# Running products and sums of the carry ahead of the passage, odd norm products of the own tiles on VectorE, and casts of the second layer at three places of a tile

### Which function is being tuned?

```python
for l in range(DEPTH):
    h = h + 0.5 * (1.0 + g1) * _swiglu(_ada_norm(h, norm_ffn1[l], sh1, sc1), ...)
    u = _ada_norm(h, norm_mix[l], sh2, sc2)
    h = h + (1.0 + g2) * _token_mix(u, positions, ...)
    h = h + 0.5 * (1.0 + g3) * _swiglu(_ada_norm(h, norm_ffn2[l], sh3, sc3), ...)

def step(hstate, inp):
    st, dec = inp
    return hstate * dec[..., None, None] + st, hstate
_, h_in = lax.scan(step, h0, (jnp.moveaxis(states, 1, 0), jnp.moveaxis(chunk_decay, -1, 0)))
y_off = jnp.einsum('bclgn,bcgrpn,bgrcl->bclgrp', cc, h_in, jnp.exp(cs))

y = y_fwd + y_bwd + xs * d_skip.reshape(SSD_GROUPS, SSD_HEADS_PER_GROUP)[:, :, None]
y = y.reshape(b_, s_, SSD_WIDTH) * jax.nn.silu(z)
y_ssd = _rms(y) * ssd_norm_w
y_attn = _window_attention(q, k, v, sink_logit)
return jnp.concatenate([y_ssd, y_attn], axis=-1) @ w_out
```

### What was edited?

1. The carry's products and sums of chunks 1 to 6 are made ahead, on POOL (carry_sum), as running products of the decays and running sums of the states, so that one product and one sum with hb give the state of any of them. The part of the sums in the output of chunks 3 to 6 (yb_ahead, y_ahead, sum_copy) is added ahead too. In the passage all four chunks use one hbb, and one carry(6) replaces carries 0 to 6.
2. The attention of the first four chunks lies at other steps; that of chunk 6, and the last product of chunk 5, go into the passage's last part, first().
3. The second norm of the last far tile is one piece of eight.
4. For tiles that come next among the own tiles, norm products 1, 3, 5 and 7 are made by DVE (by_rstd_odd) instead of POOL.
5. The casts of the second layer's weights are issued at three places of a tile (9, 13, 17) instead of four (1, 6, 11, 16).

```diff
-        att = {0: ((3, 0), None, None), 1: ((3, 1), None, None), 2: ((3, 2), None, None), 3: ((4, 0), 3, None), 4: ((4, 1), None, 3), 5: ((4, 2), None, None),
-               8: ((5, 0), 4, None), 10: ((5, 1), None, 4), 12: ((5, 2), None, None), 14: ((6, 0), 5, None), 16: ((6, 1), None, 5), 18: ((6, 2), None, None),
-               20: (None, 6, None), 23: (None, None, 6)}
+        att = {0: ((3, 0), None, None), 1: ((3, 1), None, None), 2: ((3, 2), None, None), 6: ((4, 0), 3, None), 8: ((4, 1), None, 3), 10: ((4, 2), None, None),
+               12: ((5, 0), 4, None), 14: ((5, 1), None, 4), 16: ((5, 2), None, None)}
+
+        sums_at = {n + 5: n for n in range(1, 7)}; ahead_at = {n + 10: n for n in NF}
...
# PE
+            def yb_ahead(n):
+                b = bank(("yb", ("S", n))); q.wait_ge(*ssd_at(n)); q.wait_ge(*s_hbc.at(("S", n))); ct_ = ssd_of(n)[0]
+                for g in range(2):
+                    m = e.matmul(ps[b][:, g * 256:(g + 1) * 256], ct_[:, g, :], hbb[:, g * 256:(g + 1) * 256], start=True, stop=True)
...
             def first():
-                for n in NF:
-                    yb(n); step_now[0] += 1.0
-                    if n > 3: y_tr(n - 1)
-                y_tr(6); q.wait_ge(*s_yma.at(6))
+                for n in NF: yb(n)
+                attention((6, 0), 5, None); attention((6, 1), None, 5); step_now[0] += 1.0
+                y_tr(3); attention((6, 2), None, None); step_now[0] += 1.0
+                y_tr(4); step_now[0] += 1.0
+                attention(None, 6, None); y_tr(5); step_now[0] += 1.0
+                attention(None, None, 6); y_tr(6); q.wait_ge(*s_yma.at(6))
...
# ACT
-                        affine("B", i, 1, u2, (range(3), range(3, 6), (6, 7))[s - 2])
+                        affine("B", i, 1, u2, ((range(8), (), ()) if i == LASTF else (range(3), range(3, 6), (6, 7)))[s - 2])
...
+            def sum_copy(n):
+                q.wait_ge(*s_cmb.at(n - 1))
+                if n > 3: q.wait_ge(*s_bo.at(("S", n - 1)))
+                e.activation(out=hbb, in_=carry_of(n - 1)[1], func=AF.Copy).then_inc(*s_hbc.tick(("S", n)))
...
             def first():
                 hb_copy(2)
-                for n in NF:
-                    hb_copy(n); y_square(n)
-                    if n > 3: ymT_out(NT1, n - 1)
-                ymT_out(NT1, 6)
+                attention((6, 0), 5, None); y_square(3)
+                attention((6, 1), None, 5); y_square(4)
+                hb_copy(6); ymT_out(NT1, 3); attention((6, 2), None, None); y_square(5)
+                ymT_out(NT1, 4); y_square(6); ymT_out(NT1, 5)
+                attention(None, None, 6); ymT_out(NT1, 6)
...
# DVE
-                    if i == LASTF and 2 <= s < 5: by_rstd("B", i, (range(3), range(3, 6), (6, 7))[s - 2])
+                    if i == LASTF and s == 2: by_rstd("B", i, range(8))
...
+            def by_rstd_odd(i, kc):
+                q.wait_ge(*s_rsA.at(i)); q.wait_ge(*s_un.at(scaled[nth["A", i, kc] - 2]))
+                e.tensor_tensor(out=nt[nth["A", i, kc] % 2], in0=xa[XB[i]][:, kc, :], in1=rstd, op=ALU.mult).then_inc(*s_ntd.tick(("A", i, kc)))
...
-            def carry(n):
-                eb, sb = carry_of(n)
-                q.wait_ge(*carry_at(n))
-                step(e.tensor_tensor(out=heads(hb2), in0=heads(hb), in1=bc(eb[:, 8:16], 2, 64), op=ALU.mult))
-                e.tensor_tensor(out=hb, in0=hb2, in1=sb, op=ALU.add).then_inc(*s_hb0.tick(n)); q.wait_ge(*s_hb0.at(n))
+            def y_ahead(n):
+                eb = carry_of(n)[0]; yp = ssd_of(n)[1]
+                q.wait_ge(*s_bo.at(("S", n))); q.wait_ge(*carry_at(n)); q.wait_ge(*ssd_at(n))
+                step(e.tensor_tensor(out=heads(scrd), in0=heads(ps[where["yb", ("S", n)]][:, 0:512]), in1=bc(eb[:, 0:8], 2, 64), op=ALU.mult))
+                e.tensor_tensor(out=yp, in0=scrd, in1=yp, op=ALU.add).then_inc(*s_yt.tick(("S", n)))
+                q.wait_ge(*s_yt.at(("S", n)))
 
             def first():
-                for n in range(3): carry(n)
-                for n in NF:
-                    y_add(n); y_gate(n)
-                    if n == 3: mod_vec(3, 5, 9)
-                    else: y_norm(n - 1)
-                y_norm(6)
+                y_add(3); y_gate(3)
+                attention((6, 0), 5, None)
+                y_add(4); y_gate(4); mod_vec(3, 5, 9); y_norm(3)
+                y_add(5); y_gate(5); y_norm(4); attention((6, 2), None, None)
+                y_add(6); y_gate(6); y_norm(5)
+                attention(None, 6, None); y_norm(6)
                 for m in range(8): resid(NT1, m)
                 by_rstd("A", NT1, range(8))
...
                     if i < NT1 and m == 5: fold(s_rqB, i, 0, sqB, s_fqB)
+                    if coming in split and 2 <= m < 6: by_rstd_odd(coming, 2 * m - 3)
                     ffn_sum(i, m, m % 4, 0 if i < NT1 else 2)
...
# POOL
+            def carry_sum(n):
+                eb0, sb0 = carry_of(n - 1); eb, sb = carry_of(n)
+                q.wait_ge(*carry_at(n - 1)); q.wait_ge(*carry_at(n)); q.wait_ge(*nt_at(("B", LASTF, 7)))
+                if n > 2: step(e.tensor_tensor(out=Fy[:, n - 3, :], in0=eb[:, 0:8], in1=eb0[:, 8:16], op=ALU.mult))
+                step(e.tensor_tensor(out=heads(rstd), in0=heads(sb0), in1=bc(eb[:, 8:16], 2, 64), op=ALU.mult))
+                step(e.tensor_tensor(out=eb[:, 8:16], in0=eb[:, 8:16], in1=eb0[:, 8:16], op=ALU.mult))
+                e.tensor_tensor(out=sb, in0=rstd, in1=sb, op=ALU.add).then_inc(*s_cmb.tick(n)); q.wait_ge(*s_cmb.at(n))
...
-                    if 1 < i < NT1 and f in (1, 6, 11, 16):
+                    if 1 < i < NT1 and f in (9, 13, 17):
                         cast, k = next(second, (None, None))
...
-                    if coming < NT1 and 2 <= m < 6: by_rstd("A", coming, rstd, (2 * m - 4, 2 * m - 3))
+                    if coming < NT1 and 2 <= m < 6: by_rstd("A", coming, rstd, (2 * m - 4,) if coming in split else (2 * m - 4, 2 * m - 3))
```

More of the change, by code:

```diff
@@ L218, in build @@
         PT = [[T(f"PT{g}{b}", [512], BF16) for b in range(3)] for g in range(2)]
-        den = T("den", [8]); hbb = T("hbb", [512], BF16)
+        den = T("den", [8]); hbb = T("hbb", [512], BF16); Fy = T("Fy", [4, 8])
         e2.close(); e1.close()
@@ L279, in build @@
         s_ntf = sig("x_rstd_first", [k for k in scaled if k[:2] in on_dve] + [("B", JO, kc) for kc in range(8)])
-        s_nt = sig("x_rstd", [k for k in scaled if k[:2] not in between + on_dve]); s_un = sig("u_kc", scaled)
+        split = [SEQ[pos[i] + 1] for i in range(1, NT3 + 1)]; by_dve = lambda k: k[0] == "A" and k[1] in split and k[2] % 2 == 1
+        s_ntd = sig("x_rstd_odd", [k for k in scaled if by_dve(k)], s_dgs)
+        s_nt = sig("x_rstd", [k for k in scaled if k[:2] not in between + on_dve and not by_dve(k)]); s_un = sig("u_kc", scaled)
         ki_ = [(i, k) for i in TI for k in range(1 if is_far(i) else 4)]
@@ L308, in build @@
         s_yta = sig("attn_tr", NF, s_yo); s_yma = sig("attn_T", NF, s_hfb)
-        nt_at = lambda k: (s_nt0 if k[:2] in between else s_ntf if k[:2] in on_dve else s_nt).at(k)
-        hb_at = lambda n: (s_hb0 if n < 3 else s_hb).at(n)
+        nt_at = lambda k: (s_nt0 if k[:2] in between else s_ntf if k[:2] in on_dve else s_ntd if by_dve(k) else s_nt).at(k)
+        hb_at = lambda n: s_hbf.at(NH + 3) if n == 2 else s_hb.at(n)
         pm_at = lambda k: (s_pm0 if k[0] < 7 else s_pm).at(k)
@@ L320, in build @@
         s_la = [dsig(f"att_in{p}", [(n, j) for n in N3Y if n % 2 == p for j in range(3)]) for p in range(2)]
-        s_bo = sig("yb_mm", N3Y, s_kv); s_yt = sig("y_sum", N3Y, s_d1); s_yg = sig("y_gated", N3Y, s_da); s_ys = sig("y_normed", N3Y, s_tab)
-        s_hb0 = sig("hb_first", range(3), s_hf); s_hb = sig("hb", range(3, NH + 3)); s_hbc = sig("hbb", range(2, NH + 3), s_kve); s_gz = sig("gss_zero", N3Y); s_gs = sig("y_squares", N3Y, s_xe); s_gr = sig("y_rstd", N3Y, s_hist)
+        s_bo = sig("yb_mm", [("S", n) for n in NF] + list(N3Y), s_kv); s_yt = sig("y_sum", [("S", n) for n in NF] + list(N3Y), s_d1); s_yg = sig("y_gated", N3Y, s_da); s_ys = sig("y_normed", N3Y, s_tab)
+        s_cmb = sig("carry_sums", range(1, 7), s_iota); s_hb = sig("hb", range(6, NH + 3)); s_hbc = sig("hbb", [("S", n) for n in NF] + [2] + list(range(6, NH + 3)), s_kve); s_gz = sig("gss_zero", N3Y); s_gs = sig("y_squares", N3Y, s_xe); s_gr = sig("y_rstd", N3Y, s_hist)
         s_sc = sig("score_mm", sco, s_seg); s_pt = sig("prob", sco, s_ex); s_pm = sig("prob_in", [k for k in sco if k[2] != 1 and k[0] > 6]); s_pv = sig("pv_mm", hv, s_y); s_ya = sig("attn_out", hv, s_m)
@@ L510, in pre @@
                     if i == LASTF and s in att and s >= 6: attention(*att[s])
+                    if i == LASTF and s in ahead_at: yb_ahead(ahead_at[s])
                     if i == LASTF and 18 <= s < 20 + NB:
@@ L534, in yb @@
                 b = bank(("yb", n))
-                q.wait_ge(*ssd_at(n)); q.wait_ge(*s_hbc.at(n - 1)); ct_ = ssd_of(n)[0]
```

(36 more changed lines are left out.)

### What did one profiled run look like?

How to read it: one execution, slowest core, us unless ns; L and a number is a source line. 1 busy time by engine, 2 the same in 40 slices (tenths; PEclk the granted TensorE clock), 3 DMA queues, 4 the chain that set the end, 5 groups by cost and what they waited for, 6 DMA issues and landing times.

```text
span 3861.0 us, 60584 instructions; the slowest of 8 cores (3797.6 to 3861.0 us)
## 1 busy us (share of the span) xinstructions
PE 3623.3 (94%) x19651; PEld 1758.5 (46%) x20024; DVE 1754.3 (45%) x2878; ACT 1586.6 (41%) x2460; POOL 1044.3 (27%) x1224
## 2 busy tenths in 40 slices
PE   4999999999999999999999999996699999999999
PEld 2444545454454544454444444443244444444444
DVE  4324445454444543354354563554545445444442
ACT  3124455554545544555434344425333333333420
POOL 1011426161634433444212112200223113113200
PEclk9999999999999988999999999997799999999999
DMA  9997575756757574756564555453356556646644
GB/s 191 194 193 208 181 205 153 217 170 186 197 166 209 167 195 133 199 168 192 158 193 153 169 166 167 148 166 85 112 152 225 178 160 213 192 148 204 205 142 160
DMA packets 295522, 677.81 MB, mean 176 GB/s; under 512 B 78992, under 2 KB 118544, under 8 KB 294832
## 3 DMA queue, kind: packets, MB, share of 16 engines
q1 hardware_dynamic: 253552, 551.78, 45.3%
q0 software_dynamic: 16752, 61.71, 10.4%
q10 hardware_dynamic: 24912, 60.44, 5.0%
HBM read 650.33 MB, written 105.30 MB: 196 GB/s over the span
## 4 chain that ended last, share of the span: by engine, by line
PE 76%; DMA 7%; DVE 6%; issue 4%; POOL 4%; ACT 3%; DVEq 0%; ACTq 0%; SPq 0%; POOLq 0%
PE ps L669 19%; PE ps L664 19%; PE ps L681 16%; PE ps L416 5%; PE ps L574 3%; DMA wgs<-wgb 3%; PE ps L423 2%; PE ps L440 2%; PE ps L638 2%; PE ps L623 2%; PE ps L619 1%; POOL nt L1365 1%; DVE acc L1070 1%; PE ps L386 1%; DMA wds<-wdb 1%
## 5 line engine op out<-in xcount | busy, mean ns | idle before, releaser
L664 PE MATMUL ps<-u,wgs 128*128 128x512 bf16 x3743 | 908.0, 382 | 31.8 <-DMA wgs<-wgb 16.6
L669 PE MATMUL ps<-u,wus 128*128 128x512 bf16 x3820 | 921.5, 382 | 10.3 <-DMA wus<-wub 7.4
L681 PE MATMUL ps<-h,wds 128*128 128x512 bf16 x3765 | 874.6, 383 | 18.4 <-DMA wds<-wdb 10.6
L1314 DVE SCALAR_TENSOR_TENSOR th<-th,ps 128x512 f32<-128x512 f32 x528 | 362.2, 686 | 790.7 <-ACT th L988 693.2
L669 PEld LDWEIGHTS ps<-u,wus 128*128 128x128 bf16 x3872 | 380.9, 98 | 473.5 <-issue 34.6
L664 PEld LDWEIGHTS ps<-u,wgs 128*128 128x128 bf16 x3872 | 369.0, 98 | 461.2 <-issue 71.1
L681 PEld LDWEIGHTS ps<-h,wds 128*128 128x128 bf16 x3872 | 375.5, 99 | 445.5 <-issue 46.4
L988 ACT ACTIVATE th<-ps 128x512 f32<-128x512 f32 x484 | 288.1, 595 | 474.4 <-PE ps L664 463.0
L1316 DVE TENSOR_TENSOR h<-ps,th 128x512 bf16<-128x512 f32 x506 | 349.7, 691 | 145.6 <-PE ps L669 95.5
L1320 DVE SCALAR_TENSOR_TENSOR xa<-ps,Gm,xa 128x512 f32<-128x512 f32 x192 | 143.4, 749 | 459.3 <-PE ps L681 398.9
L1365 POOL TENSOR_TENSOR nt<-xa,rstd 128x512 f32<-128x512 f32 x216 | 283.3, 1339 | 164.6 <-ACT rstd L711 140.1
(11 more groups left out here) (303 smaller groups left out, 3996.2 us busy)
## 6 DMA issues: line engine op xcount, KB each, us to landing
wgs<-wgb SPq DMA_DIRECT2D x242, 512.0 KB, 4.6
wus<-wub SPq DMA_DIRECT2D x242, 512.0 KB, 5.8
wds<-wdb SPq DMA_DIRECT2D x352, 352.0 KB, 3.4
wr<-winb ACTq DMA_DIRECT2D x89, 512.0 KB, 4.1
xa<-xT SPq DMA_DIRECT2D x64, 512.0 KB, 7.3
X<-xa SPq DMA_DIRECT2D x32, 512.0 KB, 11.4
xa<-X SPq DMA_DIRECT2D x32, 512.0 KB, 7.0
outT<-xa SPq DMA_DIRECT2D x32, 512.0 KB, 7.8
```

Of the source, the lines that this page charges most:

```text
L664: m = e.matmul(ps[b][:, 0:512], wg[w % 2][:, kc, j * 128:(j + 1) * 128], u1[:, kc, :], start=kc == 0, stop=kc == KC - 1)
L669: m = e.matmul(ps[b + 1][:, 0:512], wu[w % 2][:, kc, j * 128:(j + 1) * 128], u1[:, kc, :], start=kc == 0, stop=kc == KC - 1)
L681: o = e.matmul(ps[m % 4][:, 0:512], wd[w % 3][:, f, :], h1[:, 11 * k + f, :], start=k + f == 0, stop=k == 1 and f == 10)
L1314: e.scalar_tensor_tensor(out=th[f % 2], in0=th[f % 2], scalar=1.0, in1=ps[b][:, 0:512], op0=ALU.add, op1=ALU.mult).then_inc(*s_sg.tick((i, ...
```

### How long did it take before?

| what | number |
|---|---|
| median of 3 runs | 3867.08 us (3853.15 to 4443.26) |
| the profiled execution | 3862.53 us, its span 3861.0 us, on core 6 |
| spans of the 8 cores | 3797.6 to 3861.0 us |
| PE busy | 3623.3 us (94%) |
| DVE busy | 1754.3 us (45%) |
| ACT busy | 1586.6 us (41%) |
| POOL busy | 1044.3 us (27%) |

### What was expected?

TensorE, busy 94% of the span, was taken as the bound, with room mainly in the passage. Passage -15, norm products -7 and casts -3 sum to -25 us, giving 3842 us, range 3818 to 3862.

### Did it help?

The edit hardly moved the run time (-0.49%).

The changed kernel took 3841.52 us (median of 6 executions, 3835.36 to 3844.08); the kernel before took 3863.48 us in 6 executions beside it. The ratio is 0.9951 with a 95% interval of 0.9933 to 0.9969: about 19 us faster, half a per cent. In some executions of any of these kernels the cores of one die run at a lower granted clock; ratios and means leave those out, and where a trace has such a die, only its other die is read.

What follows compares the result with a forecast made beforehand.

Steps and rivals of the forecast that it cites:

- The total: Whole kernel: sum of all terms -25 us, predicted 3842 us, range 3818 to 3862; chance of within 2% 0.95.
- The own tiles: In the own tiles TensorE waits 14.5 and 11.6 us for GpSimd; half its norm products go to VectorE, worth -7 us.
- The passage: Between the last far tile and the output stage, about 2620 to 2762 us, where TensorE waits on VectorE and ScalarE: -15 us.
- The six carries off the chain: After the last far state, running products and sums made earlier by GpSimd take six VectorE operations off the chain: -4.9 us.
- a shorter round of gate and norm: Four rounds of carry, product, sum, gate and norm become VectorE work without carry waits, 26.1 to 21 us: -5.
- the four rounds with the two attention blocks: End of the passage: four VectorE rounds, with two blocks' attention, about 5 us, moved in among them, were to take 21 us.
- The attention moved out of the last states and the second norm in one piece: Attention leaves the stretch ahead of the last states, and the last far tile's second norm runs whole: together -10 us.
- The eight VectorE operations of the ahead part: In the passage, eight new VectorE operations of 0.7 us each were to cost 5 us.
- The casts: Casts once in four less per tile and off its start take part of the 16.6 us wait for gate weights: -3.
- The strongest way to the other side: VectorE's odd products delay residual sums in eight tiles; GpSimd's new sums slow VectorE and delay weighted copies: about 3880 us.
- two-input operations of 1.09 us down to 0.70: In the passage's four rounds, VectorE operations taking 1.09 us beside GpSimd were to fall to the carries' 0.70 us.

### Why the total was right and two of its terms were not

The main cause of the measured outcome is that GpSimd was relieved in the own tiles. The four kernels that have the odd norm products on VectorE took 0.9971, 0.9980, 0.9974 and 0.9951 of the time before; the four that leave them on GpSimd, the kernel before among them, 1, 1.0005, 0.9996 and 1.0004. Over the four pairs that differ in the odd products alone, these are worth 12.5 us on the mean, give or take 6.5; with everything else of the change and without them the kernel took 1.0004 of the time before, and nothing of the gain was left. Alone they gave 11 us and the whole change 19. Whether the passage or the casts add to that beside them isn't shown: with either one of the two the gain was 8 and 10 us.

The traces put the gain where the odd products are, in the first stage. On the median of the cores that stage was 4.9 us shorter with them alone, 7.1 beside the casts, 16.5 beside the passage and 13.0 beside both.

*The total.* Forecast was 3842 us, 25 less than 3867.08; measured were 3841.52. The time came out within a microsecond, but by luck in part: the terms missed on both sides, and 3867.08, a median of three executions, stands 8 us above 3859.0, the mean of the four executions of the kernel before that count. Against the kernel beside it the change gave 19 us, not 25.

*The own tiles: forecast -7, measured about -12.5.* The mechanism was as forecast. GpSimd made each tile's norm products at 1.3 us each and behind them in its queue the decay inputs (Lb) and weighted copies (xdb) that TensorE waits for. With half of the products of eight tiles on VectorE (0.86 us each) TensorE's waits for the two fell from 16.1 and 11.9 us to 11.6 and 6.5, on the mean of the cores, and to the same two numbers in each of the four kernels with the odd products. These 9.9 us (8.0 to 9.7 in the other three pairs) came back in part: 1.0 us at ScalarE's QT and 1.8 at GpSimd's qb, so 7.1 stay, which is the forecast term. The waits for DMA, which the forecast left out, took back some more: all waits of TensorE together fell by 3.4, 3.5, 5.6 and 5.8 us in the four pairs (the odd products alone, beside the casts, beside the passage, beside both).

What the forecast also left out is the clock. In the three pairs that can be compared inside a set of runs the mean granted clock rose by 0.0014, 0.0011 and 0.0012. The clock has two levels, 2.4 and 1.2 GHz, so 0.0012 is 0.0025 of 3833 us, 9 us less at the lower one, and up to 5 us of work where TensorE had work then. This is an estimate from the clock rows. In the traces the time at the lower level in the first stage went, on the median of the cores, from 42.7 us to 30.7, from 51.2 to 34.1 and from 41.0 to 29.0 in three pairs; in the fourth, the odd products alone, it stayed at 39.3. That the fewer waits are what kept the clock up is argued, not shown.

The Trainium skill, "TensorE: Matmul & The Clock Gate", section "HAM oscillation — how this bites in real kernels", tells of matmuls that go on at half the clock after TensorE has waited for its input. The traces agree: in the changed kernel with the attention of chunks 4 and 5 at its old steps, five convolution matmuls took 2.34 us after a wait of 7.18 us and 1.25 us before it.

*The passage: forecast -15, measured -3.3 in the changed kernel's trace, and none of it sure in the time.* This is the step that failed, in three of its terms.

- The six carries off the chain (-4.9) and a shorter round of gate and norm (-5) were to give -9.9; carry and first() went from 32.0 to 26.1 us, -5.9. The carries are gone as forecast. So the four rounds with the two attention blocks, forecast at 21 us, took 26, and gave 1 us of the 5. VectorE's busy time there fell from 21.14 to 17.41 us, but the forecast took it as work without a wait, and 8.8 us of the 26.2 are idle, in many small waits; the longest are 1.6 us for a matmul and 1.3 for the norm weights.
- The attention moved out of the last states and the second norm in one piece were to give -10. The norm gave 2.2; the last states took 20.5 us instead of 20.0, and projection and convolution 42.3 instead of 38.1. The attention of chunks 4 and 5 was moved into the convolution's steps, where it stands in the way: with it at its old steps the passage was 133.2 us instead of 136.4.
- The eight VectorE operations of the ahead part were priced at 5 us by their own durations. With the ahead part left out the passage took 127.5 us: it costs 8.9. Its price is the waits it puts into in-order queues, not VectorE's 5.6 us: TensorE stands at its four pairs of matmuls for ScalarE's copies 8.6 us in all, on core 6. The clock fell before them, at 2644.05 us, inside a wait of 4.28 us for the moved attention. With the ahead part left out it fell inside the same wait, at 2625.80 us of that trace, but was back at 2.4 GHz at 2632.62; in the changed kernel it stayed down until 2708.90. So the change pays 8.9 us in the middle of the passage for what it takes off its end.

In the four pairs with and without the passage's change the passage itself is 2.2 to 3.6 us shorter each time, and the time, by the ratios, 3 us longer to 11 shorter, mean 1 shorter. A mean that is good to 6.5 us can't show a gain of 3.

*The casts: forecast -3, measured -2 on the mean of the four pairs, which isn't clear of zero.* Taken alone they gave 0.9996 of the time before. The mechanism was only partly as forecast: TensorE's waits for DMA in the first stage, after its first 100 us, are 39.6 us on the mean of the four kernels with four places and 36.6 with three, but in the second stage, where nothing is cast, they are 3.4 with four places and 6.4 with three. The stages follow: on the mean of the cores and the four pairs of traces the first is 7.7 us shorter with three places and the second 3.6 longer. Where the second stage's 3 us of waits come from stays open.

*The strongest way to the other side*, VectorE too loaded in the own tiles and GpSimd's sums in the passage, did not come: TensorE's waits for VectorE's hidden values (h) in the first stage are 2.0 us on the mean of the cores, against 1.3 before and 2.1 with the casts alone, without the odd products; GpSimd's sums were done 39 us before its next weighted copy was wanted.

*VectorE beside GpSimd.* The forecast took two-input operations of 1.09 us down to 0.70 once GpSimd's carries were gone. These are means of a slow and a fast one: in the kernel before two of the four sums y + yp took 1.37 and 1.48 us and two of the four gates 1.34 and 1.56, and the others 0.69. All four slow ones had started while GpSimd was at a carry; a gate that had started just before one took 0.69. In the changed kernel the gates all took 0.69, and of the sums one took 1.50, started while GpSimd was at one of the two carries that are left in first(), and three 0.69. The operation that takes one input from PSUM was 0.69 us in both kernels, with a carry of GpSimd beside it or not. The Trainium skill, "GPSIMD Engine Reference", section "1. Specifications", has GpSimd contend with VectorE instructions that have two SBUF inputs; these rows agree with it, and the one with a PSUM input too.

### What carries over to other kernels?

Where TensorE waited less than 2 us at a time for an engine whose queue held work for two readers, moving a half of the other work to an engine with room gave 12.5 us for 7 us of waits. Work put ahead into idle time is not free on in-order queues: price it by what it makes the next instructions wait for, and by the clock at which TensorE goes on, not by its own duration. With several small parts in one change, run them in combinations, each beside the kernel before on the same chip: a total can be right while its terms are not.

### What did the runs show of the hardware?

- A wait of 7.18 us on TensorE cost more than itself: the next five 128x512 convolution matmuls took 2.34 us against 1.25 just before.
- A VectorE sum or gate of two 128x512 fp32 inputs in SBUF took 1.34 to 1.56 us when it started while GpSimd was at a product or sum of a carry, and 0.69 us when it started before one or without one.
- The slowest core is not the same from one execution to the next, and the eight spans of one execution lie 63 us apart in the profile before and 39 in the one after, more than the whole effect. The mean of the eight spans of one and the same kernel was 3837.6 us on one chip and 3830.1 and 3830.7 on two others.
- A row of the chain of waits that names a transfer is as long as the transfer: 12.63 us for the norm weights, of which VectorE stood 1.3.
